# Gathering expert rows by two transfers of 4 KB rows instead of one of 8 KB rows

**Profiler page.** The page is one execution under the profiler, slowest core; times in us unless marked ns, Lnnn a source line. Parts: engine busy times, 40 slices in busy tenths (PEclk is TensorE's granted clock), DMA queues, the critical chain, the costliest instruction groups (busy, mean ns, idle before and its releaser), DMA issues.

```text
span 2372.7 us, 36494 instructions
## 1 busy us (share of the span) xinstructions
PE 2304.7 (97%) x14626; PEld 1949.5 (82%) x14626; DVE 1377.7 (58%) x2948; ACT 548.0 (23%) x1769; POOL 334.0 (14%) x390
## 2 busy tenths in 40 slices
PE   8999999999999999999999989999999999999998
PEld 7558999998999884599999989989866668776665
DVE  5845898994444478468889844444663332464334
ACT  2121225541101122322255301011310001451001
POOL 0000124441111200011244311111000000000000
PEclk9999999999999999999999999999999999999999
DMA  6313899999999942159999999999435433304341
GB/s 237 107 71 142 342 380 419 417 411 422 421 415 421 422 166 106 36 194 364 389 418 417 412 421 421 412 421 376 174 147 208 164 120 122 128 36 168 152 177 54
DMA packets 88326, 642.34 MB, mean 271 GB/s; under 512 B 11947, under 2 KB 14546, under 8 KB 15710
## 3 DMA queue, kind: packets, MB, share of 16 engines
q1 hardware_dynamic: 55676, 420.85, 44.8%
q0 software_dynamic: 31488, 218.34, 22.4%
q10 hardware_dynamic: 994, 0.82, 0.1%
HBM read 638.69 MB, written 1.06 MB: 270 GB/s over the span
## 4 chain that ended last, share of the span: by engine, by line
PE 85%; DMA 11%; DVE 2%; ACT 1%; issue 1%; SPq 0%; DVEq 0%; PEldq 0%
PE bank L960 22%; PE bank L982 14%; DMA weight_ring<-in_experts 11%; PE bank L644 8%; PE bank L678 8%; PE bank L601 5%; PE bank L566 4%; PE bank L971 3%; PE bank L615 2%; PE bank L879 2%; PE bank L631 2%; PE bank L520 2%; PE bank L1172 1%; PE bank L590 1%; PE bank L660 1%; PE bank L1216 1%
## 5 line engine op out<-in xcount | busy, mean ns | idle before, releaser
L982 PE MATMUL bank<-arena,weight_ring 128*128 128x152 f32 x4096 | 546.1, 294 | 31.8 <-DMA weight_ring<-in_experts 31.8
L982 PEld LDWEIGHTS bank<-arena,weight_ring 128*128 128x128 f32 x4096 | 531.8, 190 | 48.0 <-DMA weight_ring<-in_experts 28.1
L960 PE MATMUL bank<-hidden_T,weight_ring 128*128 128x152 f32 x4096 | 544.5, 293 | 0.0
L960 PEld LDWEIGHTS bank<-hidden_T,weight_ring 128*128 128x128 f32 x4096 | 533.1, 190 | 0.9
L2021 DVE CUSTOM_DVE_ANT_0 arena<-arena 128x1024 f32<-128x1024 f32 x208 | 258.3, 1242 | 335.6 <-DMA arena<-in_expert_rows,choice_by_pair 334.8
L1297 POOL DMA_INDIRECT arena<-in_expert_rows,choice_by_pair x208 | 216.8, 1043 | 832.6 <-DVE arena L2034 502.2
L2034 DVE SCALAR_TENSOR_TENSOR arena<-arena,pair_weights 128x1024 f32<-128x1024 f32 x202 | 260.2, 1288 | 14.5 <-ACT pair_weights L1494 14.0
L1492 ACT ACTIVATE pair_weights<-pair_dots 128x1 f32<-128x1 f32 x208 | 41.7, 200 | 526.8 <-DVE pair_dots L2021 526.7
L678 PE MATMUL bank<-arena 128*128 128x512 f32 x352 | 161.5, 592 | 0.0
L2242 DVE TENSOR_TENSOR arena<-arena 128x256 f32<-128x256 f32 x64 | 27.2, 425 | 226.4 <-ACT arena L1560 226.4
L601 PE MATMUL bank<-hidden_T,weight_ring 128*128 128x256 f32 (+1 forms) x576 | 131.6, 386 | 3.3 <-DMA weight_ring<-in_dense_h 3.0
(11 more groups left out here) (377 smaller groups left out, 2714.8 us busy)
## 6 DMA issues: line engine op xcount, KB each, us to landing
weight_ring<-in_experts SPq DMA_DIRECT2D x256, 1024.0 KB, 10.3
weight_ring<-in_dense_h SPq DMA_DIRECT2D x22, 2048.0 KB, 8.3
weight_ring<-in_mlp SPq DMA_DIRECT2D x32, 1024.0 KB, 6.8
arena<-in_mlp SPq DMA_DIRECT2D x32, 1024.0 KB, 6.8
weight_ring<-in_dense_nsa SPq DMA_DIRECT2D x9, 2048.0 KB, 7.8
weight_ring<-in_dense_rg SPq DMA_DIRECT2D x7, 2048.0 KB, 7.7
arena<-in_expert_rows,choice_by_pair POOLq DMA_INDIRECT x208, 11.2
arena<-distance_bias_scratch SPq DMA_DIRECT2D x2, 768.0 KB, 5.5
```

The lines of the kernel that those rows point to most:

```text
L960: last = mm(bank[s % 3][:, 0:DT_TOK], w[:, k * P:(k + 1) * P], HT[:, k, 0:DT_TOK], start=k == 0, stop=k == KD - 1)
L982: last = mm(bank[4 + k // 2][:, (k % 2) * DT_TOK:(k % 2 + 1) * DT_TOK], w[:, k * P:(k + 1) * P], HACT[:, s, :], start=s == 0 and k % 2 == ...
```

**Timings so far.**

- time, median of 3 runs: 2377.78 us (2370.82 to 2380.6)
- the profiled execution: 2374.57 us, span 2372.7 us
- TensorE busy: 2304.7 us (97%)
- VectorE busy: 1377.7 us (58%)
- ScalarE busy: 548.0 us (23%)
- GpSimd busy: 334.0 us (14%)
- granted TensorE clock, mean: 0.995
- moved by DMA: 642.34 MB, mean 271 GB/s

**Computes.**

```python
def peer_ffn(x, w_query, sub_keys, down, up):
    ...
    top_s, pos = lax.top_k(cand_s, K)
    idx = jnp.take_along_axis(cand_i, pos, axis=-1)
    gate = jax.nn.softmax(top_s, axis=-1)

    def expert_block(args):
        xb, ib, gb = args
        a = jnp.einsum('thkd,td->thk', down[ib], xb).astype(jnp.float32)
        c = (gb * jax.nn.gelu(a)).astype(up.dtype)
        return jnp.einsum('thk,thkd->td', c, up[ib]).astype(x.dtype)
    ...
```

**Change tried.** The table `expert_rows` of 8 KB rows becomes two tables of 4 KB rows, and each gather becomes two indirect DMAs with the same row numbers, one into each half of the buffer. Both count on the same semaphore, and `dot` waits for both.

```diff
@@ -1294,9 +1294,10 @@
                     if paced_by(j) > 0:
 
                         pool.wait_ge(S["step_used"], paced_by(j))
-                    pool.indirect_dma_start(PAIR[:, j % GBUF, :], None, I["expert_rows"],
-                                            bass.IndirectOffsetOnAxis(ap=picked[:, 0, j:j + 1].bitcast(U32), axis=0)).then_inc(
-                                                pair_loaded[j % GBUF], 16)
+                    for half in range(2):
+                        pool.indirect_dma_start(PAIR[:, j % GBUF, half * D:(half + 1) * D], None, I[("expert_rows_down", "expert_rows_up")[half]],
+                                                bass.IndirectOffsetOnAxis(ap=picked[:, 0, j:j + 1].bitcast(U32), axis=0)).then_inc(
+                                                    pair_loaded[j % GBUF], 16)
 
                 def late(s):
 
@@ -2014,7 +2015,7 @@
                 def dot(j):
 
                     n = len(range(j % GBUF, TILES, GBUF)) * l
-                    dve.wait_ge(pair_loaded[j % GBUF], 16 * (n + j // GBUF + 1))
+                    dve.wait_ge(pair_loaded[j % GBUF], 32 * (n + j // GBUF + 1))
                     if j == TILES0 + TILES1:
                         dve.wait_ge(S["pair_rows"], 11)
                     rows = PAIR[:, j % GBUF, 0:D]
@@ -2539,7 +2540,7 @@
     up = a["peer_up"].reshape(DEPTH, NKEYS, NKEYS, D).transpose(0, 2, 1, 3)
     pairs = lambda v: v.reshape(DEPTH, NKEYS // 2, 2, P, D).transpose(0, 1, 3, 2, 4).reshape(DEPTH, NKEYS // 2, P, 2 * D)
     m["experts"] = np.concatenate([pairs(down), pairs(up)], 1)
-    m["expert_rows"] = np.concatenate([a["peer_down"].reshape(-1, D), a["peer_up"].reshape(-1, D)], 1)
+    m["expert_rows_down"], m["expert_rows_up"] = a["peer_down"].reshape(-1, D), a["peer_up"].reshape(-1, D)
     gates = np.concatenate([a["rg_w_a_2"][0], a["rg_w_x_2"][0]], 2).reshape(D, 512)
     rg_in = blocks_of(a["rg_w_in_2"][0])
     m["dense_rg"] = np.concatenate([rg_in[2:4], rg_in[0:1], blocks_of(gates), rg_in[1:2], blocks_of(a["rg_w_out_2"][0])])
```

**Outcome.** The edit cost 2.3% of the run time.

The kernel after takes 2429.32 us (2427.74 to 2434.77, four runs), the kernel before 2377.55 us (2370.82 to 2380.6): a ratio of 1.0226, with a 95% interval of 1.0198 to 1.0253. That is 52 us more. The profiled execution has a span of 2428.6 us, and TensorE's mean granted clock is 0.976 where it was 0.995.

What follows compares the result with a forecast made beforehand. The prediction took transfers on full DMA engines to set the time where the change acts. It added 8 us and 2 us, for smaller packets and second issues, to 2378 for 2388 us, 8 times in 10 between 2354 and 2420.

Steps and rivals of the forecast that it cites:

- the mechanism: Full stretches: if engines take turns by packet, weights gain share, TensorE waits less and gathers come later; no price given.
- The step that failed: Expert layers: most of TensorE's saved wait for weights (31.8 us) was expected to return as a wait for last gathered tiles.
- the price of the packets: Full stretches, 880 us: 4 KB packets cost the gather queue 1 to 3%, at 4 us per 1%, 4 to 12 us.
- the issues: GpSimd: 208 added issues of 1,043 ns, 217 us, hidden by its waits and four buffers; 0 to 3 us on the path.
- The other side: Layer ends: weights win turns, gathers still end under the next section's first projections, TensorE's 31.8 us mostly go; about 2352 us.

**Why the prediction was wrong.**

The forecast was 2388 us (2354 to 2420). It came to 2429.32 us, against 2377.55 us before.

**The main cause.** In the second product, in which TensorE multiplies by the experts' `up` rows as their transfers come in, the gathers' packets are 4 KB beside weights in packets of 8 KB, and the weights take a larger part of the DMA engines: 59.4 instead of 55.4% of their time from 600 to 700 us, the gathers 41.9 instead of 45.4%. The weights get all that TensorE can use, the second product runs without waits (272.8 and 275.7 us instead of 293.5 and 294.5), and the gathers fall behind: as it ends in the first layer, 15 of the 104 tiles are still to be weighed instead of 4. TensorE then waits 38 us a layer for them. With the split kept to the tiles of the second product the kernel took 2416.55 us, 40 of the 52 us. With the weights cut to 4 KB packets as well, and nothing else changed, that wait vanished: the turn, from the second product's last matmul to the next section's first projection, went from 47.6 us back to 8.5 us, and the time to 2410.51 us. With only the weights cut, in the kernel before, the gathers landed in 9.4 us instead of 12.0. The Trainium skill, in "DMA: Bandwidth & Descriptors", section "Queues, rings and completion order", states that a DMA engine goes round the queues a packet at a time; these three runs agree.

**Right: the mechanism.** The prediction said, as an "if" without a price, that the weights might gain turns, that TensorE would wait less for them and that the gathers would come later. All three happened: the waits of 31.8 us went to nothing, and VectorE's waits for gathers rose from 334.8 to 421.2 us.

**The step that failed: that most of the saved wait returns as a wait for the last tiles, so that the two come to about nothing.** It was argued from the same bytes and engines that are full throughout. Over both layers the second products saved 39.5 us and the turns cost 78.0 us, twice as much, because the engines are not full throughout any more. Before, they ran at 423 GB/s from 800 us up to the next section at 830 us. After, in the stretch in which TensorE waits, they run at 315 GB/s:

```profile
core 0: us, PE busy (x) PEld busy (x) DVE busy (x) ACT busy (x) POOL busy (x), PEclk, DMA share, GB/s
800.00:854.00 54.00, 15.56 (x97) 12.27 (x95) 29.24 (x42) 9.90 (x30) 27.64 (x24) 0.65 0.86 314
806.00:844.00 38.00, 0.82 (x7) 0.59 (x5) 25.00 (x32) 6.89 (x24) 22.07 (x19) 0.57 0.88 315
```

The expert weights are all in by then, the next section's third block waits for the last tiles, and the rest goes tile after tile through four buffers, each a gather, a dot product and an addition. GpSimd, which now issues twice for each tile, is busy for 22.07 of these 38 us, and the chain of work that ended last passes through these issues for 12.6 us. So a part of the long turn can be the second issue's; no run separates it. As an estimate from these rows: 38 us at 315 instead of 420 GB/s leaves 9.5 us of transfers undone in each layer. A stall of TensorE that is spread over the second product lets the gathers go on beside it; the same bytes at its end leave nothing to do beside them. The idle time also costs clock: the granted clock is 0.57 on average over those 38 us, so for most of them it is at the lower level, 1.2 GHz, and from the end of the wait to the first projection it takes 9.2 us instead of 7.1. With about 5 us for the price of the gathers' packets (an estimate: 3.6%, as measured below, of 42.4% of 311 us), these three make 16 to 17 of the 19 us by which second product and turn together grew in each layer; the rest stays open.

**Too small: the price of the packets.** Four to 12 us were allowed, for 1 to 3% of the gathers' time. From 540 to 790 us an engine moved 25.9 GB/s of 8 KB gathers before (47.68 MB in 46.0%) and 25.0 GB/s of 4 KB gathers after (42.35 MB in 42.4%): 3.6%, or, at the prediction's 4 us for each per cent, 14 us. Cutting the packets of the weights alone cost 22 us (2398.45 against 2376.39 us) and left the turns at 8.5 us, so small packets alone don't explain 52 us. The Trainium skill, in "DMA: Bandwidth & Descriptors", section "Specifications", gives 512 B as the least for full rate; here 4 KB rows were measurably slower than 8 KB rows, and the measurement decides.

**Too small: the issues.** GpSimd's second issue was put at 0 to 3 us, since GpSimd waits 832.6 us ahead of its gathers. But in the second half of the first product, TensorE's multiplication by the experts' `down` rows, it also multiplies late activations (L1306 after), in order with the gathers. In the first product of the first layer ScalarE waits for that 35.2 us after the change and 3.1 us before:

```profile
ACT weight_ring L1471 <- POOL arena L1306: 35.2, 18, 3.2
ACT weight_ring L1470 <- POOL arena L1305: 3.1, 2, 1.7
```

Over both layers the matmuls that form the gates then wait 8.3 us for ScalarE, and the first products were 4.5 and 11.0 us longer; with the split in the second product alone they weren't longer at all. How much of the 15.5 us is issue time, how much the later landing and how much the price of the packets wasn't separated: holding GpSimd by an added operation made them 11.4 and 13.8 us longer, but slowed VectorE too.

**The other side.** A time of about 2352 us needed the gathers to end under the next section's projections. Four tiles fit there (they did before); with 15 left, eleven had to be worked off ahead of it.

**What to carry to other kernels.**

When two streams keep the DMA engines full, the sizes of their packets bear on who gets the engines, though the bytes are the same: halving the gathers' packets alone took their 18.83 MB in 100 us down to 16.79. The shares don't follow the sizes exactly, since a stream takes no more than its user asks for. Before giving one stream more, look at what waits for the other at the end of the stage, and whether anything can run beside that wait: a wait that is spread out and shared is cheaper than the same bytes left to the end. An engine with hundreds of idle microseconds can still be on the path where it has other work in order with the operation that is doubled.

**What the runs showed of the hardware.**

- From 540 to 790 us of the first expert layer, weights and gathers moved 56.95 and 47.68 MB with both in packets of 8 KB, 60.91 and 42.35 MB with the gathers alone in 4 KB, and 54.72 and 47.12 MB with both in 4 KB.
- Fetching each tile by two transfers into 64 neighbouring partitions each, with 8 KB packets and the same bytes, cost 684 us (3060.71 against 2376.39 us); both transfers fetched the same 64 rows, and which of the two cost the time no run separates. The DMA engines showed a full share and moved 253 GB/s where they had moved 420, and the weights on the other queue were slowed as well: 13.29 MB in 53.9% of 100 us, or 15.4 GB/s per engine instead of 26.0. The Trainium skill's "DMA: Bandwidth & Descriptors", section "The descriptor swizzle", says that in a transfer to 128 partitions each engine writes one port of the memory, and that the engines for partitions 0 to 63 write the even ports. Whether the half transfers were slow because each reached fewer ports no run here shows.
- Packets of 4 KB moved 3.6 to 4.2% fewer bytes per engine and time than packets of 8 KB, on the gather queue (25.9 to 25.0 GB/s) and on the weight queue (26.0 to 24.9), and the other queue's 8 KB packets kept their rate (25.7).
- An add of 128x512 values on GpSimd ahead of each gather (208 of 1081 ns) made VectorE's busy time 52.9 us longer (1377.7 to 1430.6 us).
